# Expert routing computed tile by tile inside the output norm, and the first expert's rows formed by one-hot products instead of a gather

**Profiler page.** How to read it: one execution, slowest core, us unless ns; L and a number is a source line. 1 busy time by engine, 2 the same in 40 slices (tenths; PEclk the granted TensorE clock), 3 DMA queues, 4 the chain that set the end, 5 groups by cost and what they waited for, 6 DMA issues and landing times. The chain is left out here.

```text
span 1709.1 us, 46599 instructions
## 1 busy us (share of the span) xinstructions
PE 1572.6 (92%) x20620; PEld 1160.8 (68%) x20620; DVE 584.1 (34%) x1561; ACT 364.6 (21%) x911; POOL 196.4 (11%) x190
## 2 busy tenths in 40 slices
PE   7999999997899899999959999999999989999980
PEld 6878868885668455555548788887878755555550
DVE  5121445665464421212154010005755522121215
ACT  1123334432501011111132001104650101111113
POOL 1000014643400300000020000000000020000002
PEclk9999999999889999999989999999999999999995
DMA  9500001000550999999981186661125389999984
GB/s 287 180 33 25 1 2 36 29 29 29 183 210 25 332 369 377 385 377 379 374 249 64 43 154 130 126 117 63 65 79 208 138 272 381 377 385 377 387 319 156
DMA packets 218262, 331.32 MB, mean 194 GB/s; under 512 B 70504, under 2 KB 117408, under 8 KB 218064
## 3 DMA queue, kind: packets, MB, share of 16 engines
q1 hardware_dynamic: 193648, 285.33, 49.0%
q0 software_dynamic: 8208, 25.57, 5.6%
q10 hardware_dynamic: 16208, 17.44, 2.9%
HBM read 295.94 MB, written 32.39 MB: 192 GB/s over the span
## 5 line engine op out<-in xcount | busy, mean ns | idle before, releaser
L2062 PE MATMUL bank<-ring_extra,xT 128*32 128x256 f32 x3600 | 201.0, 382 | 0.9 <-DVE xT L1740 0.9
L2529 PE MATMUL bank<-x_early,ring 128*128 128x256 f32 (+1 forms) x768 | 171.1, 383 | 3.2 <-DMA ring<-in_b_w_q 1.7
L2062 PEld LDWEIGHTS bank<-ring_extra,xT 128*32 128x32 f32 x3600 | 115.2, 110 | 79.4 <-issue 4.3
L2529 PEld LDWEIGHTS bank<-x_early,ring 128*128 128x128 f32 x768 | 144.9, 190 | 26.1 <-issue 2.6
L2062 PE MATMUL bank<-ring,xT 128*32 128x256 f32 x2544 | 141.3, 380 | 0.9 <-DVE xT L1740 0.9
L1745 DVE TENSOR_TENSOR sg<-sg,bank 128x128 f32<-128x128 f32 x96 | 27.0, 281 | 295.9 <-ACT sg L1927 295.9
L2062 PEld LDWEIGHTS bank<-ring,xT 128*32 128x32 f32 x2544 | 81.4, 110 | 55.4 <-issue 2.0
L1927 ACT ACTIVATE sg<-bank 128x128 f32<-128x128 f32 x96 | 26.6, 277 | 351.3 <-PE bank L2062 351.3
L386 PE MATMUL bank<-mix,ring 128*128 128x260 f32 x448 | 100.5, 384 | 0.0
L2080 PE MATMUL bank<-ring_extra,hT 128*32 128x256 f32 x1680 | 96.6, 380 | 0.4 <-issue 0.4
L386 PEld LDWEIGHTS bank<-mix,ring 128*128 128x128 f32 x448 | 84.5, 190 | 15.3 <-ACT k L568 2.4
(11 more groups left out here) (428 smaller groups left out, 2320.6 us busy)
## 6 DMA issues: line engine op xcount, KB each, us to landing
ring_extra<-in_moe_w_gate SPq DMA_DIRECT2D x75, 512.0 KB, 10.4
ring_extra<-in_moe_w_up SPq DMA_DIRECT2D x75, 512.0 KB, 12.7
ring_extra<-in_moe_w_down SPq DMA_DIRECT2D x37, 1024.0 KB, 14.9
ring<-in_moe_w_down SPq DMA_DIRECT2D x29, 1024.0 KB, 15.0
ring<-in_moe_w_gate SPq DMA_DIRECT2D x57, 512.0 KB, 10.3
ring<-in_moe_w_up SPq DMA_DIRECT2D x57, 512.0 KB, 13.0
ring<-in_a_w_rkv SPq DMA_DIRECT2D x12, 1024.0 KB, 10.3
expert_out<-yo ACTq DMA_DIRECT2D x128, 96.0 KB, 6.4
```

The source lines that it names most:

```text
L2062: ins = pe.matmul(ps[u][32 * q:32 * q + 32, 0:256], xT[:, kt, 32 * u:32 * u + 32], gate_up(w, kt % 2, q), start=kt == 0, stop=kt == KT - 1)
L2529: ins = pe.matmul(ps[2 * (job % 3) + h][:, 0:n], w[:, kt_, rr, :], z[:, kt_, lo:lo + n], start=kt_ == 0, stop=kt_ == 7)
```

**Starting point.**

| | before |
|---|---|
| median of 3 runs | 1721.96 us (1720.33 to 1723.42) |
| the profiled execution: its own time / its span | 1710.88 us / 1709.1 us |
| TensorE busy in the span | 1572.6 us (92%) |
| VectorE / ScalarE / GpSimd busy | 584.1 / 364.6 / 196.4 us |
| mean granted clock of TensorE | 0.968 |
| bytes moved by DMA | 331.32 MB, mean 194 GB/s |

**Reference program.**

```python
def hier_moe(x, w_gc, b_gc, w_gf, b_gf, w_gate, w_up, w_down):
    xt = x.reshape(-1, D_MODEL)
    n = xt.shape[0]
    pc = jax.nn.softmax((xt @ w_gc + b_gc).astype(jnp.float32), axis=-1)
    pg, gi = lax.top_k(pc, 1)                      # one group of four
    lf = jnp.einsum('td,dge->tge', xt, w_gf) + b_gf
    lf = jnp.take_along_axis(lf, ..., axis=1)[:, 0]
    pf = jax.nn.softmax(lf.astype(jnp.float32), axis=-1)
    pe, ei = lax.top_k(pf, MOE_TOP_K)              # two experts of that group
    pe = pe / jnp.sum(pe, axis=-1, keepdims=True)
    expert_id = gi * MOE_EXPERTS_PER_GROUP + ei
    comb = ...                                     # weights (pg * pe) at expert_id
    y = jnp.zeros_like(xt)
    for e in range(MOE_EXPERTS):
        h = jax.nn.silu(xt @ w_gate[e]) * (xt @ w_up[e])
        y = y + comb[:, e:e + 1] * (h @ w_down[e])
    return y.reshape(shp)

def trunk(...):
    for layer in range(DEPTH):
        h = ...                                    # time mix or attention, with its output product
        x = layer_norm(ALPHA * x + h, p['ln_g'][layer, 0], p['ln_b'][layer, 0])
        m = hier_moe(x, ...)
        x = layer_norm(ALPHA * x + m, p['ln_g'][layer, 1], p['ln_b'][layer, 1])
```

**Patch.** A class `Routing` holds the routing of one layer. While the norm goes on, VectorE marks the chosen experts of each tile as its logits come (`select`), TensorE counts the rows ahead (`rank`, one product with `earlier` and one with `ones` for each tile before it), and VectorE makes one-hot marks of the places in experts 0 and 1 (`pick`). The rows of expert 0 come from products of the normed rows with these marks (`gather`, 8 for a tile, summed over tiles in two banks), already turned as the gate and up products need them. So expert 0 has no indirect gather and no turn; expert 1 keeps its gather. The fill products (`keep_busy`) of this stretch go. The list of expert 1 and the counts of all experts are formed after the last tile's rows of expert 0. The scatters, the load of the lists and the gathers from expert 2 on are as before.

```diff
+class Routing:
+
+
+    def __init__(self, core, v_x, logits):
+        S = core.sem
+        self.logits = logits
+        self.picks = v_x[:, 0:2 * TILES * CAP].rearrange("p (u t c) -> p u t c", u=2, t=TILES)
+        self.cleared, self.done, self.selected = S("route_cleared"), S("route_step"), S("route_selected")
+        self.ranked, self.marked, self.picked = S("route_ranked"), S("route_marked"), S("route_picked")
+        self.steps = 0
+
+    def place(self, core, own, room):
+        by_tile = lambda a: a.rearrange("p (t e) -> p t e", t=TILES)
+        self.chosen, self.mine = core.sb(own, "chosen", [128, TILES, 16]), core.sb(own, "mine", [128, TILES, 16])
+        self.first, self.second = by_tile(room[:, 0:100]), by_tile(room[:, 100:200])
+        self.best, self.next = by_tile(room[:, 200:225]), by_tile(room[:, 225:250])
+        self.less, self.low, self.gap = room[:, 250:270], room[:, 270:275], by_tile(room[:, 275:295])
+
...
+    def select(self, core, dve, i, t, n):
+
+        def step(ins):
+            self.steps += 1
+            ins.then_inc(self.done, 1)
+            dve.wait_ge(self.done, self.steps)
+
+        each = lambda a: a.rearrange("p (g e) -> p g e", e=4)
+        one = lambda a: a.rearrange("p (g o) -> p g o", o=1)
+        wide = lambda a: one(a).to_broadcast([n, 5, 4])
+        rank4 = core.c("rank16")[0:n, 0:4].rearrange("p (o e) -> p o e", o=1).to_broadcast([n, 5, 4])
+        scores, less, low = self.logits[0:n, t, :], self.less[0:n, :], self.low[0:n, :]
+        first, second = self.first[0:n, t, :], self.second[0:n, t, :]
+        for src, top, of in ((scores, self.best[0:n, t, :], first), (less, self.next[0:n, t, :], second)):
+            if of is second:
+                step(dve.scalar_tensor_tensor(less, first, 3.0 * NEG, scores, ALU.mult, ALU.add))
+            step(dve.tensor_reduce(one(top), each(src), AX, ALU.max))
+            step(dve.tensor_tensor(each(of), each(src), wide(top), ALU.is_equal))
+            step(dve.tensor_tensor(each(of), each(of), rank4, ALU.mult))
+            step(dve.tensor_reduce(one(low), each(of), AX, ALU.max))
+            step(dve.tensor_tensor(each(of), each(of), wide(low), ALU.is_equal))
+        chosen = self.chosen[0:n, t, :]
+        step(dve.tensor_tensor(chosen, first[:, 4:20], second[:, 4:20], ALU.add))
+        dve.tensor_tensor(each(chosen), each(chosen), one(first[:, 0:4]).to_broadcast([n, 4, 4]), ALU.mult).then_inc(self.selected, 1)
+
+    def rank(self, core, pe, i, order, bank):
+        if i:
+            pe.wait_ge(self.marked, i)
+        for j in range(i):
+            pe.matmul(bank[:, 16 * i:16 * i + 16], core.c("ones"), self.chosen[:, order[j], :], start=j == 0, stop=False)
+        pe.wait_ge(self.selected, i + 1)
+        pe.matmul(bank[:, 16 * i:16 * i + 16], core.c("earlier"), self.chosen[:, order[i], :], start=i == 0, stop=True).then_inc(self.ranked, 1)
+
+    def pick(self, core, dve, i, t, n, bank):
+        dve.wait_ge(self.ranked, i + 1)
+        mine = self.mine[0:n, t, :]
+        dve.scalar_tensor_tensor(mine, bank[0:n, 16 * i:16 * i + 16], 1.0, self.chosen[0:n, t, :], ALU.add, ALU.mult).then_inc(self.marked, 1)
+        dve.wait_ge(self.marked, i + 1)
+        for e in range(2):
+            dve.tensor_tensor(self.picks[0:n, e, t, :], core.c("within")[0:n, :], mine[:, e:e + 1].to_broadcast([n, CAP]), ALU.is_equal).then_inc(self.picked, 1)
+
+    def gather(self, pe, i, t, n, rows, banks):
+        pe.wait_ge(self.picked, 2 * i + 1)
+        for kt in range(KT):
+            at = CAP * (kt % 4)
+            ins = pe.matmul(banks[kt // 4][:, at:at + CAP], rows[0:n, t, kt * 128:(kt + 1) * 128], self.picks[0:n, 0, t, :],
+                            start=i == 0 and kt % 4 == 0, stop=i == 4 and kt % 4 == 3)
+            if i == 4 and kt == 3:
+                ins.then_inc(self.gathered, 1)
+        return ins
...
-                if i == 4 and kt == 4:
-                    pe.wait_ge(kept_last, 1)
-                elif kt % 4 == 0:
+                if kt % 4 == 0:
                     pe.wait_ge(kept, 2 * i + kt // 4 + 1)
                 ins = pe.matmul(ps[4][0:n, 20 * t:20 * t + 20], x[:, kt, 128 * t:128 * t + n], wr[:, kt, 0:20], start=kt == 0, stop=kt == KT - 1)
             ins.then_inc(lg, 1)
...
-                if q == 2:
+                if q == (1 if t else 2):
                     if t == 0:
                         pe.wait_ge(sp_made, 1)
+                    else:
+                        route.rank(core, pe, t - 1, order, ps[5])
                     turn(t)
-                if q == 3:
...
-        pe.wait_ge(added, 13)
-        keep_busy(core, pe, ps[0], 3)
+        route.rank(core, pe, 3, order, ps[5])
+        pe.wait_ge(added, 14)
+        route.gather(pe, 0, 4, REQ, final_rows, ps)
         turn(4)
         logits(4)
...
+        def select(i):
+            logits(i)
+            dve.wait_ge(lset, i + 1)
+            route.select(core, dve, i, order[i], tile_rows(order[i]))
+
+        def pick(i):
+            route.pick(core, dve, i, order[i], tile_rows(order[i]), ps[5])
+
+        route.clear(dve)
         dve.wait_ge(core.router_landed, 16 * 8)
         add_requests()
         scale(0)
@@ -1501,26 +1585,27 @@
                           ALU.mult).then_inc(sp_made, 1)
         dve.wait_ge(sp_made, 1)
         dve.tensor_reduce(shift_part[:, :], spread[:, :, :].rearrange("p k c -> p c k"), AX, ALU.add).then_inc(sp_made, 1)
-        dve.wait_ge(lset, 1)
         for t in range(4):
             add(t, 0)
             add(t, 1)
             finish(t, 0)
             finish(t, 1)
-            add(t, 2)
-            if t == 0:
+            if t:
+                pick(t - 1)
+            else:
+                add(0, 2)
                 dve.wait_ge(sb_done, 1)
                 dve.tensor_tensor(base[:, :], ps[5][:, 0:20], br, ALU.add).then_inc(sp_made, 1)
                 dve.wait_ge(sp_made, 3)
-            logits(t)
+            select(t)
+            if t:
+                add(t, 2)
             add(t, 3)
             scale(t + 1)
+        pick(3)
         finish(4, 0)
-        dve.wait_ge(turned, 10)
-        dve.tensor_copy(x[:, 4:8, 3 * 128:4 * 128], ps[7][:, :].rearrange("p (q t) -> p q t", q=4)).then_inc(kept_last, 1)
         finish(4, 1)
-        logits(4)
-        dve.wait_ge(lset, 6)
+        select(4)
...
+        route.pick(core, dve, 4, 3, 128, ps[5])
+        step(dve.tensor_tensor(g[:, :, :, 0], route.logits[:, :, 0:4], route.best[:, :, 0:1].to_broadcast([128, TILES, 4]), ALU.subtract), "group_logits")
+        step(dve.tensor_tensor(gap, route.next[:, :, 1:5], route.best[:, :, 1:5], ALU.subtract))
+        step(dve.tensor_tensor(gap, gap, route.first[:, :, 0:4], ALU.mult))
+        step(dve.tensor_reduce(s[:, :, 5:6], gap, AX, ALU.add), "pair_logit")
+        dve.wait_ge(xt, 2)
+        dve.tensor_copy(xT[:, 4:8, :], ps[1][:, 0:4 * CAP].rearrange("p (q t) -> p q t", q=4)).then_inc(xc, 2)
+        dve.wait_ge(listed, 1)
+        dve.tensor_copy(first[0:CAP, 0:1], ps[3][0:CAP, 0:1]).then_inc(lists_made, 1)
...
-        step(dve.tensor_tensor(over[:, :, :], at[:, TILES, :].rearrange("p (e o) -> p e o", o=1).to_broadcast([128, 16, 7]),
-                               core.c("steps").rearrange("p (o k) -> p o k", o=1).to_broadcast([128, 16, 7]), ALU.is_gt))
+        step(dve.tensor_tensor(over[:, :, :], ps[4][:, 0:16].rearrange("p (e o) -> p e o", o=1).to_broadcast([128, 16, 7]),
+                               core.c("steps").rearrange("p (o k) -> p o k", o=1).to_broadcast([128, 16, 7]), ALU.is_gt), "counted")
...
+        act.wait_ge(route.gathered, 1)
+        act.activation(xT[:, 0:4, :], ps[0][:, 0:4 * CAP].rearrange("p (q t) -> p q t", q=4), ACT.Copy).then_inc(first_copied, 1)
...
-        keep_busy(core, pe, ps[0], 4)
-        pe.wait_ge(d, steps["selected"])
-        pe.matmul(ps[5][:, 0:16 * (TILES + 1)], core.c("ones"), chosen[:, :, :].rearrange("p s e -> p e s"), start=True, stop=True).then_inc(rk, 1)
-        pe.matmul(ps[4][:, 0:80], core.c("earlier"), chosen[:, 1:TILES + 1, :].rearrange("p t e -> p (t e)"), start=True, stop=True).then_inc(rk, 1)
-        for e in range(2):
-            pe.wait_ge(d, steps[f"picked{e}"])
-            for t in range(TILES):
-                ins = pe.matmul(ps[6 + e][0:CAP, 0:1], picks[:, e, t, :], core.c("ids")[:, t:t + 1], start=t == 0, stop=t == TILES - 1)
-            ins.then_inc(listed, 1)
-        keep_busy(core, pe, ps[0], 4)
-        pe.wait_ge(lists_made, 2)
+        for i in range(1, 4):
+            if i == 3:
+                route.rank(core, pe, 4, (4, 0, 1, 2, 3), ps[5])
+            route.gather(pe, i, i - 1, 128, final_rows, ps)
+        route.gather(pe, 4, 3, 128, final_rows, ps).then_inc(xt, 2)
+        pe.wait_ge(route.picked, 10)
+        for t in range(TILES):
+            n = tile_rows(t)
+            ins = pe.matmul(ps[3][0:CAP, 0:1], route.picks[0:n, 1, t, :], core.c("ids")[0:n, t:t + 1], start=t == 0, stop=t == TILES - 1)
```

(71 more changed lines are left out.)

17 lines of the change are left out of this document (3 added, 14 removed).

**Forecast.** It took the lists' chain to expert 2's rows as the bound: 4.7 us later a layer, about 1 us regained, 3.7 to 4 us net, 8 us in all; 1730 us, between 1719 and 1743, slower 0.73.

**Outcome.** The kernel now needs 0.66% more time.

| | before | after |
|---|---|---|
| median of 6 runs each, taken together | 1720.97 us (1715.36 to 1723.42) | 1731.68 us (1728.25 to 1733.48) |
| after / before, with its 95% interval | | 1.0066 [1.0047, 1.0086] |
| the profiled execution: its own time / its span | 1710.88 / 1709.1 us | 1731.67 / 1729.9 us |
| TensorE busy in the span | 1572.6 us | 1596.9 us |
| VectorE / ScalarE / GpSimd busy | 584.1 / 364.6 / 196.4 us | 596.7 / 366.8 / 192.6 us |

The kernel is 0.66% slower, about 11 us. The profiled execution of before is faster than every timed run of before, so the two traces lie 20.8 us apart and the times only 10.7; the traces tell where the time goes, the ratio how much it is. Part of the gap between the traces lies ahead of the change: the first output product of layer 0 starts at 484.08 us before and at 489.47 us after.

What follows compares the result with a forecast made beforehand.

Steps and rivals of the forecast that it cites:

- the lists come later and VectorE's counting waits for TensorE: Routing, each layer: VectorE counts only after TensorE's totals; lists 3.3 us later, plus 1.4 us of rank products, 4.7 us.
- The rank products in the norm: In the norm, each layer: rank products of the earlier tiles, about 12 passes, add 1.4 us.
- VectorE's first count: After the last logits: VectorE starts counting spills only after the totals, at about 566.7 us instead of 563.4.
- expert 0 starts 8 us earlier: After the last logits: 11.0 us of TensorE work in series, so expert 0 starts near 567 us instead of 575.1.
- whatever delays the lists is paid in full at the rows of expert 2: At expert 2's rows: the lists' chain ends last (waits 1.36 and 2.57 us before), so its 4.7 us delay counts fully.
- the head start of TensorE turns into a wait: Expert 0 to expert 2: TensorE's 8 us earlier start only becomes a longer wait for expert 2's rows.
- About 1 us back from quieter DMA: While TensorE waits, weight traffic stops; the load and gather of the lists may land about 1 us sooner.
- the sum (2 x 4 us): Both layers: 4.7 us of delay less about 1 us, 3.7 to 4 us a layer net, 8 us in all.

**Why the forecast time was right and its path was not.**

**The main cause.** Ten indirect scatters, issued by GpSimd in 12.4 us, slow the TensorE products that run beside them. The change delays them by 9.2 us a layer, onto the gate and up products of expert 0, 192 instructions, two to a float32 product. Those take 21.25 us in layer 0 and 23.7 us in layer 1, where the profiled execution before had 12.0 and 10.5. With the scatters left out, the changed kernel's products take 10.5 us in both layers and the kernel 1709.4 us instead of 1731.7 (0.9943 and 1.0066 of the time before). With half of them it takes 1720.0 us (1.0003). With the one-hot formings taken out and the gather put back, the loss is still there: 1.0060 [1.0042, 1.0078] of the time before. And the kernel before, with nothing changed but a wait that holds the scatters until expert 0's rows are there, takes 1.0070 [1.0046, 1.0095] of its time; the change gives 1.0066 [1.0047, 1.0086].

The two profiled executions add up to the same. After, the products take 9.2 and 13.2 us longer, they start 2.8 and 1.7 us earlier after the first output product, and the two waits for expert 2's rows, 3.9 us together, are gone: 14.0 us of the 15.4 by which the traces differ from the first output product of layer 0 on.

The windows of the changed kernel, layer 0: stretch, its length, busy time of each engine with its instructions, the granted clock of TensorE, DMA share, GB/s.

```profile
core 0: us, PE busy (x) PEld busy (x) DVE busy (x) ACT busy (x) POOL busy (x), PEclk, DMA share, GB/s
...
560.00:566.00 6.00, 6.00 (x28) 5.71 (x28) 2.03 (x6) 1.20 (x2) 0.00 (x0) 0.50 0.40 116
...
578.00:584.00 6.00, 6.00 (x116) 3.64 (x112) 5.18 (x26) 0.32 (x1) 1.72 (x2) 1.00 1.05 350
584.00:588.00 4.00, 3.61 (x43) 1.40 (x35) 1.47 (x5) 0.00 (x0) 2.93 (x3) 1.00 1.04 349
588.00:592.00 4.00, 2.25 (x14) 0.57 (x13) 0.00 (x0) 0.00 (x0) 2.99 (x4) 1.00 1.06 269
592.00:596.00 4.00, 1.69 (x10) 0.51 (x9) 0.00 (x0) 0.00 (x0) 2.69 (x3) 1.00 0.42 92
```

Between 578 and 584 us TensorE is busy throughout. From 584 to 596 us, beside the scatters (582.9 to 595.3), its busy time falls from 3.61 to 1.69 us in 4 us, at a granted clock of 1.00, that is 2.4 GHz: it is not the clock that slows it here. It is not the weight traffic either: without scatters the same products take 10.5 us beside 350 GB/s of DMA, and here they are slowest beside 92 GB/s. Nor is it data that the profile could name, by the list of waits (L2126 is the line of the gate and up products; total us, times, longest):

```profile
PE bank L2126 <- issue: 7.9, 10, 1.5
```

Ten gaps, "issue": the profile shows no semaphore that came late. The gaps are 7.9 us of the 24 us by which the products of the two layers exceed 2 x 10.5 us; the rest is within the bursts, where products stand further apart than the 55 ns (10.5 us / 192) of the undisturbed stretch, and in products at a lower clock: behind the bursts (granted clock 0.63 from 596 to 599 us in layer 0, 0.51 from 1396 to 1406 us in layer 1), and in layer 1 also ahead of the scatters, where the first 96 products take 6.7 us instead of 5.2 (0.68 from 1382 to 1387 us). So some 1.5 us of layer 1's 23.7 are not the scatters'.

The steps of the forecast (1730 us; measured 1731.7):

- **That the lists come later and VectorE's counting waits for TensorE: right, but the delay was twice the forecast.** Forecast 4.7 us a layer, measured 9.2. The rank products in the norm cost 1.6 us (forecast 1.4). Behind the last output product VectorE's first count, which waits for the totals, starts 7.5 us later than before (forecast 3.3). About 4.6 us of that are the clock: behind the last output product TensorE ran the rank products and the formings of the request rows, and from 560 to 566 us the granted clock is 0.50 (1.2 GHz), with TensorE busy for 6.00 of the 6.00 us. The last turn then takes 1.97 us instead of the 1.07 of the tile before it, the last logits 3.60 instead of 1.86, and the formings of two tiles 5.77 where those of the next two take 3.79. The 3 us that are left are the wait as forecast.
- **That expert 0 starts 8 us earlier: half of it.** Its first product comes 21.1 us after the last output product in layer 0 where it came 25.5 us after it: 4.4 us earlier, and only 2.8 us earlier counted from the first output product, as the rank products lengthen the norm. The half clock covers the miss: the turn, the logits and the formings that it slowed, by 4.6 us together, stand ahead of expert 0 too.
- **That whatever delays the lists is paid in full at the rows of expert 2: wrong.** This is the step that failed. Before, TensorE waited for these rows 1.36 us in layer 0 and 2.57 us in layer 1; after, it doesn't wait at all, though they are gathered later. Expert 0's products have become so slow that the rows are there first. With the scatters delayed by 7.5 us (layer 0) in the kernel before, TensorE doesn't wait for these rows either. With the scatters moved 2.7 us forward in the changed kernel, by an order that also starts expert 0 3.4 us later, nothing is gained (1.0101 [1.0075, 1.0126] of the time before). Their cost is not the chain that they end but the products that they lie over. The wait hasn't vanished as such: with five of the ten scatters, and products less slow, it is back in layer 0, 2.49 us.
- **That the head start of TensorE turns into a wait: right in effect, not in kind.** It is spent inside expert 0's products.
- **About 1 us back from quieter DMA: it came, but on a path that no longer sets the end.** From the start of the load of the lists to GpSimd's next gather it takes 3.7 and 3.1 us in the two layers, beside 254 and 78 GB/s of DMA, instead of 5.2 and 5.9 us beside 399 and 341 GB/s. TensorE doesn't wait for these rows.

So it is by luck that the sum (2 x 4 us) came near the measured 11 us: one of its terms, the wait, is zero, and the one that made the loss, the slowed products, was not in it.

What the change is worth by itself can be read with the scatters gone from both kernels: 0.9943 [0.9923, 0.9962] and 0.9947 [0.9930, 0.9965], no difference. Scatters cost the kernel before 0.53%, about 9 us, and the changed one 1.2%, about 21 us; the difference is the loss. Of before's 9 us, its trace shows 3.9 as the two waits for expert 2's rows. The rest it can't show: the profiled execution of before took 1710.88 us, 1.1 us more than the median without scatters and less than every timed one. Whether the products slow down in its other executions too is open. Without scatters all gathers from expert 2 on read one row; what that does to the time is not measured.

Why the changed kernel isn't faster without scatters, its traces show in part. There it turns the rows of expert 1 98.8 us after the first output product of layer 0, the kernel before 103.0, so it is 4.2 us ahead; at the first turn behind the experts it is only 1.0 us ahead (391.9 and 392.9 us). From the end of the last down product to that turn the five traces with routing by tiles take 25.2 to 26.6 us, the three of the kernel before 21.6 to 24.0. What makes this stretch longer no run tests.

The Trainium skill, "SBUF — State Buffer", section "Who interferes with whom", says: "DMA never contends with a compute engine." Taken at its word, the products beside the scatters would have stayed at 10.5 us and the kernel near 1709 us. With ten scatters they take 21.25 and 23.7 us, and the measurement decides. The runs don't tell the place: ports of SBUF, of which that section speaks, or something else on the way of TensorE's work.

What stays open is that path. In the changed kernel and in each of the four others that kept some or all scatters, in both layers, the first gap within expert 0's products comes 5 to 8 us after the first scatter's start, and the last gap ends within about 2 us of the end of the last scatter's issue, also where the transfers were reported landed some 6 us after that. This points to the issuing of the scatters rather than to their landing, but no run separates the two. In the profiled execution before, scatters and products ran side by side for 5.6 us without a gap, 6.5 us in layer 1; no run explains that. Nor is "issue" a sign of scatters alone: without them, the kernel before has one such gap, 0.97 us, in the products of expert 1.

**What to carry to other kernels.**

Before an early start is bought with a later batch of small indirect transfers, look at what the batch will then run beside: here 9.2 us of delay turned waits of 1.4 and 2.6 us into products twice as long. A dense stretch whose waits read "issue", at full granted clock, while another queue works through tiny transfers, is tested in one run by holding back or leaving out that queue's work. And a count of passes prices products only at the clock that is granted in their new place.

**What the runs showed of the hardware.**

- Ten indirect scatters of 4-byte row numbers, 1.0 us of GpSimd each and 12.4 us in all, about double the time of 192 product instructions of 128 x 256 running beside them (10.5 us to 21.25 and 23.7 us). With five they take 3.9 and 5.3 us more, of which 1.6 us in the second layer are a lower clock ahead of the scatters.
- In the slowed stretch, bursts of 3 to 5 products start 1.43 us apart (588.55, 589.98, 591.41), and 1.44 us apart in the kernel before with one wait more (581.90, 583.34). Instructions, too, come by DMA in this trace (queue q8, of the kind "instruction": 166 packets, 2.72 MB). The Trainium skill, "Runtime: NRT & Kernel Launch", section "Instruction fetch mechanics", says that a sequencer fetches the next 16 KiB block of instructions while it works on the last, which is mostly hidden. Late fetches would fit waits that read "issue", but the trace speaks against one fetch for each burst. From 588 to 599 us, with five of layer 0's six gaps, its DMA queues carry weights and scatters and no packet of instructions (packets, MB, share of 16 engines):

```profile
q1 hardware_dynamic: 627, 1.92, 67.8%
q0 software_dynamic: 263, 0.00, 1.8%
```

From 1392 to 1401 us, with all four gaps of layer 1, there is none either. What holds TensorE there stays open.

- TensorE was granted half its clock while it was busy all the time: 0.50 from 560 to 566 us, where the turn, the logits and the first formings ran, 0.65 from 566 to 571 us and 1.00 from 571 to 578 us. In the kernel before, with products that kept TensorE busy for 4.06 of 6 us, the same window had 0.88. But the kernel before has such stretches too: 0.50 from 575 to 578 us, where its products of expert 0 begin (12.0 us for the 192, 10.5 in layer 1), and 0.50 from 1360 to 1366 us, with TensorE busy for 5.20 of 6 us. What the change moved is which work lies in them.
